# Convolution in tiles of eight taps by 16 channels, spread over the FFN up stage

**Profiler page.** One profiled execution on the slowest core, in us unless ns is written; L12 is line 12 of the kernel. 1 busy time (PEld: TensorE's weight loads), 2 busy tenths in 40 slices (PEclk: granted clock), 3 DMA queues, 4 the chain that ended last, 5 costly groups with the idle time before them and its releaser, 6 DMA issues.

```text
span 3161.5 us, 51362 instructions; the slowest of 8 cores (3141.0 to 3161.5 us)
## 1 busy us (share of the span) xinstructions
PE 2942.9 (93%) x15435; PEld 1362.1 (43%) x15710; DVE 1931.8 (61%) x3113; ACT 1352.4 (43%) x2045; POOL 1274.7 (40%) x1354
## 2 busy tenths in 40 slices
PE   4598777899999999999999999999999999999988
PEld 2244332344444444444444444444444444444433
DVE  4354655653777557764677637765576646774486
ACT  3585246543353425434263424534253433634151
POOL 6134113164343533365243633454332743434142
PEclk9799899999999999999999999999999999999989
DMA  8798898856665769577675767657694766656543
GB/s 274 275 331 295 312 295 301 288 185 207 184 180 174 222 199 208 178 216 193 202 208 158 217 215 198 185 177 198 208 218 165 217 209 183 188 181 166 193 125 139
DMA packets 270621, 669.29 MB, mean 212 GB/s; under 512 B 99984, under 2 KB 130704, under 8 KB 258192
## 3 DMA queue, kind: packets, MB, share of 16 engines
q1 hardware_dynamic: 232368, 535.16, 57.9%
q0 software_dynamic: 24304, 81.01, 7.9%
q10 hardware_dynamic: 13680, 49.81, 4.0%
HBM read 528.29 MB, written 85.46 MB: 194 GB/s over the span
## 4 chain that ended last, share of the span: by engine, by line
PE 75%; DMA 9%; DVE 4%; POOL 4%; issue 3%; ACT 3%; SPq 0%; ACTq 0%; DVEq 0%; POOLq 0%
PE PS L471 35%; PE PS L569 11%; PE PS L778 8%; PE PS L697 6%; DMA Y<-weights 3%; PE PS L712 3%; PE PS L738 3%; PE PS L535 3%; POOL T L1548 2%; DMA RET<-weights 1%; ACT WR L811 1%; PE PS L622 1%; DMA SF<-weights 1%; PE PS L603 1%; PE PS L618 1%
## 5 line engine op out<-in xcount | busy, mean ns | idle before, releaser
L471 PE MATMUL PS<-BA,WR 128*128 128x512 bf16 x3256 | 738.4, 383 | 48.5 <-DVE FR L1118 34.3
L471 PE MATMUL PS<-BB,WR 128*128 128x512 bf16 x3012 | 688.7, 381 | 25.3 <-ACT BB L831 8.4
L1118 DVE SCALAR_TENSOR_TENSOR FR<-PS,PAR,FR 128x511 f32<-128x511 f32 x704 | 508.0, 746 | 74.5 <-ACT ZHT L1072 35.8
L471 PEld LDWEIGHTS PS<-BA,WR 128*128 128x128 bf16 x3328 | 327.2, 99 | 449.4 <-issue 68.2
L471 PEld LDWEIGHTS PS<-BB,WR 128*128 128x128 bf16 x3072 | 299.3, 98 | 377.6 <-issue 30.2
L569 PE MATMUL PS<-WR,BB 128*128 128x512 bf16 x1997 | 448.3, 381 | 7.9 <-DVE XFS L1115 2.7
L1548 POOL TENSOR_TENSOR RET<-FR 128x512 bf16<-128x512 f32 x176 | 224.3, 1274 | 500.0 <-ACT FR L1059 500.0
L1069 ACT ACTIVATE FR<-PS,PAR 128x512 f32<-128x512 f32 x352 | 272.9, 779 | 243.3 <-PE PS L471 214.4
L1548 POOL TENSOR_TENSOR RET<-XFS 128x512 bf16<-128x512 f32 x128 | 160.2, 1272 | 436.7 <-DVE XFS L1115 435.4
L569 PEld LDWEIGHTS PS<-WR,BB 128*128 128x128 bf16 x2048 | 200.4, 98 | 249.6 <-issue 13.9
L778 PE MATMUL PS<-WR,RET 128*128 128x512 bf16 x1290 | 288.0, 382 | 10.7 <-ACT WR L811 8.5
(11 more groups left out here) (154 smaller groups left out, 3620.8 us busy)
## 6 DMA issues: line engine op xcount, KB each, us to landing
WR<-weights_bf SPq DMA_DIRECT2D x651, 512.0 KB, 4.8
weights_bf<-WR ACTq DMA_DIRECT2D x95, 512.0 KB, 10.5
Y<-weights SPq DMA_DIRECT2D x32, 1024.0 KB, 10.5
RET<-weights SPq DMA_DIRECT2D x29, 1024.0 KB, 12.1
h_kept<-T POOLq DMA_DIRECT2D x32, 512.0 KB, 3.7
T<-h_kept SPq DMA_DIRECT2D x32, 512.0 KB, 7.7
GV<-rowvecs POOLq DMA_DIRECT2D x31, 512.0 KB, 6.8
RET<-UM SPq DMA_DIRECT2D x112, 135.0 KB, 6.8
```

Source lines behind the costliest of these rows:

```text
L471: ins = pe.matmul(out, lhsT=W[:, kt, cols], rhs=X[:, kt, :], start=kt == 0, stop=kt == 7)
L1118: return dve.scalar_tensor_tensor(out=out, in0=in0, scalar=scalar, in1=in1, op0=op0, op1=op1)
```

**Starting point.**

| | us |
|---|---|
| time, median of 3 runs | 3157.26 (3153.23 to 3158.05) |
| the profiled execution, time | 3163.09 |
| its span, slowest core | 3161.5 |
| TensorE busy | 2942.9 (93%) |
| VectorE busy | 1931.8 (61%) |
| ScalarE busy | 1352.4 (43%) |
| GpSimd busy | 1274.7 (40%) |

**Computes.**

```python
cv, cg, q, k, v, g, ga, gb = jnp.split(z, SPLIT_IDX, axis=-1)
u = cv * jax.nn.sigmoid(cg)
u = causal_depthwise_conv(u, conv_dw_w[i], conv_dw_b[i])      # 31 taps, 1024 channels
u = jax.nn.silu(layer_norm(u, conv_ln_g[i], conv_ln_b[i]))
y_conv = u @ w_conv_o[i] + b_conv_o[i]
...
a = causal_depthwise_conv(h @ w_ffn_up[i], ffn_dw_w[i], ffn_dw_b[i])
a_gate, a_val = jnp.split(a, 2, axis=-1)
f = (jax.nn.silu(a_gate) * a_val) @ w_ffn_down[i]
```

**Modification.** The convolution's layout becomes eight taps of 16 channels on 128 partitions. Even and odd tokens are kept apart: the 32 output rows of a column group are 2 phases x 16 channels, so a matmul has 256 columns, there are 4 steps, and each feature tile has 2 x 4 x 4 matmuls of 256 columns. The copies are 64 a block, each of 16 partitions x 2,172 bf16 in one run. In blocks 1 to 6 the tile of feature f goes behind the up pair f+3; VectorE empties the bank into `Y32`, ScalarE squares it from SBUF, GpSimd adds it up, inside their FFN loops. The convolution at the end of block 0's FFN and the one at the start stay whole, and ScalarE empties them in halves of 256 columns. The 64 copies are issued ahead of the four chunks of up pairs 2 and 3 (16 ahead of each), all of them behind the last `cv` tile; at the start 40 go out from GpSimd and 24 from ScalarE. The result of the SiLU goes to a tile of its own and 16 further copies a block (`conv_turn`) bring it to the channel order of the output projection. The weights and constants are permuted to match.

```diff
             def conv(b):
                 for f in range(8):
...
+            def conv_tile(b, f, W):
+                key = ("dw", b, f)
+                if f == 0:
+                    if b == 0:
+                        pe.wait_ge(ur0_here, 640)
+                        pe.wait_ge(ur1_here, 384)
+                    else:
+                        pe.wait_ge(ur_here, 1024 * b)
+                bk = take(key)
+                for gg in range(2):
+                    for kq in range(4):
+                        for q in range(4):
+                            g = 2 * q + gg
+                            ins = pe.matmul(bk[32 * q:32 * q + 32, 256 * gg:256 * gg + 256], lhsT=W[:, (f % 2) * 32 + g * 4 + kq, :],
+                                            rhs=UR[:, f, g, 4 * kq:4 * kq + 256], start=kq == 0, stop=kq == 3)
+                ins.then_inc(P.full_sem(key), 1)
...
-                    bk = take(key)
-                    for kq in range(8):
-                        for g in range(4):
-                            ins = pe.matmul(bk[32 * g:32 * g + 32, :], lhsT=W[:, (f % 2) * 32 + g * 8 + kq, :],
-                                            rhs=UR[f // 4][:, f % 4, g, 4 * kq:4 * kq + 512], start=kq == 0, stop=kq == 7)
-                    ins.then_inc(P.full_sem(key), 1)
+                    conv_tile(b, f, W)
...
                             mm8(bk[:], Wu[part], slice(q * 128, (q + 1) * 128), BA).then_inc(P.full_sem(key), 1)
-                if b + 1 < nblk:
-                    conv(b + 1)
+                    if 1 <= b < nblk - 1 and jp >= 3:
+                        if jp % 2 == 1:
+                            Wc = chunk(b + 1, ("cw", (jp - 3) // 2), 64, ("dw", b + 1, jp - 2))
+                        conv_tile(b + 1, jp - 3, Wc)
+                if b == 0:
+                    conv(1)
...
+        def ur_rows(i):
+            g, j = i // 8, i % 8
+            n, lo = 11264 + 2176 * g, 2176 * (j % 2) + j // 2
+            return RX[16 * j:16 * j + 16, n:n + 2172], UM[16 * g:16 * g + 16, lo:lo + 2172]
...
             def conv_out(b, f):
                 key = ("dw", b, f)
+                if b > 1:
+                    if f == 0 and b + 1 < nblk and not first(b + 1):
+                        act.wait_ge(u_kept, nonfirst(b + 1) + 1)
+                    if f >= 2:
+                        act.wait_ge(sq_used, 6 * (b - 2) + max(f - 2, 1))
+                    act.wait_ge(*P.freed(key))
+                    act.activation(out=SQR[:, f % 2, :], in_=Y32[:, f, :], func=AF.Square).then_inc(sq_made, 1)
+                    return
...
                         silu(j - 1)
                     if j % 2 == 1 and j < 16:
                         cast(b, 62 + j - 1)
+                    if 1 <= b < nblk - 1 and j % 2 == 1 and j >= 7:
+                        conv_out(b + 1, (j - 7) // 2)
...
+            def conv_y(b, f):
+                key = ("dw", b, f)
+                dve.wait_ge(*P.full(key))
+                tt2(Y32[:, f, :].rearrange("p (g t) -> p g t", g=2), bank(key)[:].rearrange("p (g t) -> p g t", g=2),
+                    pc("cdb", 2 * f, 2).unsqueeze(2).broadcast_to([128, 2, 256]), ALU.add).then_inc(P.free_sem(key), 1)
...
                     tt2(A[:, :, 0:2], A[:, :, 0:2], CORR[:, :, j, :], ALU.add).then_inc(f_conv, 1)
                     if b == 0 and j % 2 == 1 and j < 16:
                         cast(62 + j)
+                    if 1 <= b < nblk - 1 and j % 2 == 1 and j >= 7:
+                        conv_y(b + 1, (j - 7) // 2)
...
+                    sp.wait_ge(*P.freed(("cv", b, 7)))
+                sp.dma_start(out=ur_rows(i)[0], in_=ur_rows(i)[1]).then_inc(ur_here, 16)
+
+            def conv_turn(b, i):
+                if i == 0:
+                    sp.wait_ge(c_silu, 8 * (b + 1))
+                q, gg, ph = i // 4, i // 2 % 2, i % 2
+                r0, r1 = 32 * q + 16 * gg, 32 * q + 16 * ph
+                sp.dma_start(out=BAF[r0:r0 + 16, 2048 * ph:2048 * ph + 2048],
+                             in_=XFS[r1:r1 + 16, 2048 + 2048 * gg:4096 + 2048 * gg]).then_inc(ba_here, 16)
...
-                if name[0] in ("ug", "uv") and name[1] >= 3 and b + 1 < nblk:
-                    k = 2 * (name[1] - 3) + (name[0] == "uv")
-                    for i in range(2 * k, 2 * k + 2):
+                if name[0] in ("ug", "uv") and name[1] >= 2 and b + 1 < nblk:
+                    k, per = 2 * (name[1] - 2) + (name[0] == "uv"), 18 if b == 0 else 4
+                    for i in range(64 * k // per, min(64 * (k + 1) // per, 64)):
                         shift_copy(b + 1, i)
```

More of the change, by code:

```diff
@@ L100, in _pcol @@
     PCOLS[name] = (sum(v[1] for v in PCOLS.values()), n)
-for _n, _w in [("bg", 16), ("cdw", 256), ("cdb", 8), ("clg", 8), ("clb", 8), ("bco", 8), ("gng", 16),
+for _n, _w in [("bg", 16), ("cdb", 16), ("clg", 16), ("clb", 16), ("bco", 8), ("gng", 16),
                ("fdw", 44 * 3), ("fdb", 44), ("zs", 8), ("epsx", 8), ("invf", 1), ("eps", 1), ("halfpi", 1)]:
@@ L110, in _vec, with _mixed, _conv_taps, _ident @@
     return np.ascontiguousarray(np.asarray(v, np.float32).reshape(-1, 128).T)
+def _mixed(v):
+    a = np.asarray(v, np.float32).reshape(8, 4, 2, 16).transpose(1, 3, 0, 2)
+    return np.stack([a, a], axis=1).reshape(128, 16)
+def _conv_taps(cw):
+    z = np.zeros((1, 1024), np.float32)
+    w = np.concatenate([z, cw, z])
+    j = np.arange(8)[:, None, None]
+    g = np.arange(4)[None, :, None]
+    p = np.arange(2)[None, None, :]
+    a = w[8 * g + j - p + 1].reshape(8, 4, 2, 8, 8, 16)
+    return np.ascontiguousarray(a.transpose(0, 5, 3, 4, 1, 2).reshape(128, 512))
+def _ident():
+    e = np.eye(128, dtype=np.float32)
+    ph = (np.arange(128) // 16) % 2
+    m = (ph[:, None] == ph[None, :]).astype(np.float32) / 1024
+    return np.ascontiguousarray(np.concatenate([e, m], axis=1))
 def _consts():
@@ L145, in _pack_params @@
     put("bg", _vec(np.asarray(inp["b_gate"][0]).reshape(-1)))
[L146 to L151, removed]
+    put("cdb", _mixed(inp["conv_dw_b"][0]))
+    put("clg", _mixed(inp["conv_ln_g"][0]))
+    put("clb", _mixed(inp["conv_ln_b"][0]))
     put("bco", _vec(inp["b_conv_o"][0]))
@@ L235, in build_nc @@
         MK = sb("MK", [128, H, 256], F32)
-        IDB = sb("IDB", [128, 128], BF16)
-        ID4 = sb("ID4", [128, 32], BF16)
-        ONB = sb("ONB", [128, 128], BF16)
+        IDT = sb("IDT", [128, 256], BF16)
+        ID16 = sb("ID16", [128, 16], BF16)
         NEGH = sb("NEGH", [128, 2], F32)
@@ L260, in build_nc @@
         PS = [ps("PS%d" % i, [128, 512], F32) for i in range(8)]
[L262 to L265, removed]
+        IDB, ONB = IDT[:, 0:128], IDT[:, 128:256]
+        RET, XFS = RX[:, 0:23296], RX[:, 23296:33536]
+        SBF = XFS[:, 0:2048].rearrange("p (s d e) -> p s d e", s=2, d=2)
+        XB = XFS[:, 2048:6144].rearrange("p (t c) -> p t c", t=4)
+        BAM = XFS[:, 2048:6144].rearrange("p (g f t) -> p f g t", g=2, f=8)
+        FC = XFS[:, 6144:10240].bitcast(F32).rearrange("p (s t) -> p s t", s=4)
+        BAF = BA[:].rearrange("p f t -> p (f t)")
+        BAV = BAF.rearrange("p (s f t) -> p f s t", s=2, f=8)
+        U = UM[:].rearrange("p (s f i) -> p f s i", s=2, f=8)
+        UA = UM[:].rearrange("p (a i) -> p a i", a=16)
         MIX = UM[:, 0:4096].rearrange("p (f t) -> p f t", f=8)
@@ L276, in build_nc @@
         HID = RET[:, 0:NJ * TB].rearrange("p (j t) -> p j t", j=NJ)
-        URA = RET[:, 11264:11264 + 8640].rearrange("p (s g t) -> p s g t", s=4, g=4)
-        URB = XFS[:, 0:8640].rearrange("p (s g t) -> p s g t", s=4, g=4)
-        UR = [URA, URB]
+        UR = RX[:, 11264:11264 + 17408].rearrange("p (g f t) -> p f g t", g=8, f=8)
+        UMF = UM[:, 0:4096].bitcast(F32).rearrange("p (n t) -> p n t", n=4)
+        SQR, YSU, QSU = UMF[:, 0:2, :], UMF[:, 2, :], UMF[:, 3, :]
+        YSBU, QSBU = UM[:, 0:512], UM[:, 512:1024]
+        CDW = RET[:, 20480:21504].bitcast(F32)
+        IDS = RET[:, 21504:21568]
         A2 = FR[:].rearrange("p (s a) t -> p s a t", s=4)
@@ L304, in build_nc @@
         CWB = FRB.rearrange("p (n c) -> p n c", c=32)
+        CWS = FRB.rearrange("p (n c) -> p n c", c=16)
+        MEAN, RSTD = ST[:, 0, 0:256], ST[:, 1, 0:256]
         ZH = ZHT[:, :].rearrange("p (c t) -> p c t", c=44)
@@ L357, in build_nc @@
         cg_made, halo_u = sem("cg_tanh"), sem("halo_u")
-        ur0_here = [sem("ur0_here%d" % i) for i in range(2)]
-        ur_here = [sem("ur_here%d" % i) for i in range(2)]
+        ur0_here, ur1_here, ur_here, ba_here = sem("ur0_here"), sem("ur1_here"), sem("ur_here"), sem("conv_out_turned")
+        sq_used, sq_made = sem("square_used"), sem("square_made")
         ys_made, qs_made = sem("conv_y_sum"), sem("conv_square_sum")
@@ L542, in conv_stats @@
                     pe.wait_ge(qs_made, b)
-                    for kind, X in (("m", YSB), ("e", QSB)):
+                    for kind, X in (("m", YSB if b == 1 else YSBU), ("e", QSB if b == 1 else QSBU)):
                         key = (kind, b)
```

(113 more changed lines are left out.)

79 lines of the change are left out of this document (36 added, 43 removed).

**Predicted.** The prediction took TensorE to set the pace where the change acts. Six blocks of 5.5 - 1.5 - 1.5 us (convolution saving, chain, copy stall) made 15 us less: 3142 us, range 3105 to 3205.

**After the run.** Slower: a run takes 7.4% more time than it did.

The changed kernel is slower: the ratio to the kernel before is 1.0736 (95% interval 1.0643 to 1.083), which on 3156.8 us is 232 us more. In some executions the cores of one die run at a lower clock and take longer: two such are left out of the ratio, but one of 3415.89 us is in it, while the two without that took 3377.3 and 3372.81 us, 3375 us on average and 218 us more than before. The page of its profiled execution (time 3377.3 us, slowest core) begins as follows.

The account below looks back on a forecast made before the run.

Parts of the forecast that it names:

- the price of a copy: SyncE's copies ahead of chunks in the up stage: 0.1 to 0.35 us each, 1 to 2 us of stall a block.
- The prediction's other side: Up pairs 2 and 3: copies cost 0.5 to 0.6 us, chunks late, about 3220 us; chance of slower 0.35.
- TensorE's saving in the convolution: Convolution matmuls: half the columns, same number; 7.1 us a block if time halves, 5.5 us counted.
- The chain of VectorE and ScalarE: Up stage: a tile adds 0.7 us to VectorE, ScalarE's square waits; 1.5 us a block may come through.
- At the start: Start and block 0: ScalarE, with four halves a tile, paces behind block 0's convolution; no saving counted at either.

**Why the prediction was wrong.**

Main cause: SyncE spends 0.62 us on issuing every copy, and the change put 64 of them, 16 ahead of each of four chunks of weights that TensorE uses up in 3.46 us apiece. The chunks left 10.5 to 10.7 us apart; TensorE stood 24.8 us in the last of the six blocks concerned (154.4 us in the whole run), and ran its next matmuls below the full clock (a granted clock of 0.61 while it stood and 0.78 just behind). Two runs show it. With this number and placing of copies put into the kernel before, and nothing else, that kernel took 1.0552 times its time (174 us, where the change cost 218 to 232). With the copies of the changed kernel spread over 18 chunks and the convolution back behind the up stage, it took 1.0104 times the time before.

- The step that failed is the price of a copy: "the new copies have an eighth of the rows, so I expect 0.1 to 0.35 us each", and from it 1 to 2 us of stall a block. The trace of before had two copies in 1.24 us, 0.62 us each, and I scaled that with the rows. It does not scale: 0.62 us for 16 partitions of one run of 4,344 bytes, 0.63 us for half that length, 0.64 us for 32 partitions of two runs. The stall was 24.8 us in the block read, not 1 to 2. The prediction's other side (0.5 to 0.6 us each, TensorE standing 10 to 20 us in each of six blocks, about 3220 us) named the mechanism, but at too small a price. Its own figures are 60 to 120 us, 3217 to 3277 us before any saving, of which it took the low end, and the range stopped at 3205; the clock was not in it.
- TensorE's saving in the convolution was forecast as 5.5 us a block, and it is there. The up stage with its convolution is 5.5 us a block shorter than before where the convolution stands whole behind it (510.5 against 543.5 us in six blocks), and 5.6 us shorter in the changed kernel than in the kernel before with the same crowding (689.8 against 723.5 us). In the changed kernel a tile of 32 matmuls takes 0.99 us from its start to the next matmul where it took 1.73, 31 ns a matmul, so 124 ns for four column groups side by side. The Trainium skill, "TensorE: Matmul & The Clock Gate", section "Back-to-back issue gap", gives the gap behind one isolated matmul of 256 columns as 262 cycles, at 2.4 GHz an estimate of 109 ns; the trace has four side by side in little more than that.
- The chain of VectorE and ScalarE was forecast to let through 1.5 us a block. The embedding stage behind the up stage grew by 5.3 us a block, from 17.5 to 22 to 23 us, and it did not grow where the kernel before got the crowding alone. In the changed kernel a pair with a tile takes VectorE 9.1 us against TensorE's 8.0, since ScalarE's square waits for VectorE's eviction and ScalarE's next accumulate comes behind it. So VectorE ended its up stage 9.7 us behind TensorE instead of 3.7. The changed kernel's timeline shows one turn of it (start us, us, engine, line):

```profile
2946.80 0.69 DVE L1186 TENSOR_TENSOR Y<-PS,PAR 128x512 f32<-128x512 f32 x1
...
2947.59 0.63 ACT L903 ACTIVATE UM<-Y 128x512 f32<-128x512 f32 x1 [3.10 <-DVE Y L1186]
2948.12 0.76 ACT L1138 ACTIVATE FR<-PS,PAR 128x512 f32<-128x512 f32 x1
...
2949.05 2.99 DVE L1189 SCALAR_TENSOR_TENSOR FR<-PS,PAR,FR 128x511 f32<-128x511 f32 x4 [1.56 <-ACT ZHT L1141]
...
2955.91 0.69 DVE L1186 TENSOR_TENSOR Y<-PS,PAR 128x512 f32<-128x512 f32 x1
```

  In the kernel before, VectorE's wait for the same small pass of ScalarE was 0.24 us:

```profile
2740.35 2.26 DVE L1118 SCALAR_TENSOR_TENSOR FR<-PS,PAR,FR 128x511 f32<-128x511 f32 x3 [0.24 <-ACT ZHT L1072]
```

  Now it is 1.56 us, and TensorE meets the lag as banks that are not free: in the last of these embedding stages it idled 2.8 us ahead of the embedding products and 1.2 us ahead of the matmul of the means, nearly all of it until a pass of VectorE was done. This is read from the trace; no run had the interleaving without any crowding. With the convolution whole behind the up stage the embedding stage is as long for another reason (ScalarE's four reads a tile, and GpSimd's sums, for which the matmul of the means waited 2.91 us). Either way nearly all of the 5.5 us that TensorE saves is given back while the tiles are emptied and summed.
- At the start nothing was counted; block 0 ended 28.1 us later on the slowest core (644.1 against 616.0 us), and 33 us later by the median of the eight cores. All 64 copies now wait for the last gated tile, where before half of them went out four tiles earlier. The changed kernel's timeline at the start:

```profile
69.19 20.10 POOL L1796 DMA_DIRECT2D RX<-UM  x40 [7.41 <-DVE UM L1189]
...
125.53 6.92 PE L561 MATMUL PS<-RX,FR 128*32 128x256 bf16 x164 [57.83 <-DMA RX<-UM]
```

  And one window of it (length; busy us and count of PE, PEld, DVE, ACT and POOL; granted clock, DMA share and GB/s):

```profile
90.00:125.00 35.00, 0.00 (x0) 0.00 (x0) 0.00 (x0) 4.77 (x4) 0.00 (x0) 0.50 1.02 306
```

  TensorE waited 57.8 us for them in one piece; before it waited 17.8 and 23.3 us with half a convolution between. Here it is not the issue that binds: the last of the 64 copies had gone out at 89.3, and in the 35 us behind it the DMA engines were busy at a share of 1.02. Two other runs kept the changed start and block 0 as they are, one with 28 copies of each later block moved to GpSimd and one with the convolution whole behind the up stage; they ended block 0 at 643.7 and 643.6 us. Which part of the start costs how much was only read from the traces, not tried; the cores of one execution differ there by up to 21 us.

**What to carry to other kernels.**

Count the DMA issues between two loads that an engine is waiting for, multiply by the queue's measured us per issue, and compare with what the engine takes for one load: a queue that works in order turns many small copies into late weights. In these runs splitting a copy in two doubled its price in the queue, however small the halves. And matmul time taken out of a stage is only won if the engines that empty its banks, and the stage behind, can give up as much.

**What was not expected of the hardware.**

- The issue of a copy on SyncE's queue took 0.62 to 0.64 us back to back for 33.9, 67.5, 67.9 and 135 KB, with DMA shares of 0.31, 0.5 to 0.6, 0.85 and about 1. Some took longer: up to 0.83 us for 135 KB in the kernel before, and 0.64 to 0.85 us for 67.9 KB where GpSimd issued copies beside it and the share was 0.81 to 1.03. The Trainium skill, "DMA: Bandwidth & Descriptors", section "Issuing engines are not separate DMA queues", says that issuing from several engines saves only the sequencer's time, "usually small relative to the DMA itself". Here it was 0.62 us beside a median of 2.9 us to landing, and 64 in a row made it the bound; moving 28 of them to another queue saved about 43 us. The section "Rules for kernel authors" there advises to coalesce small transfers, those under 64 KB being mostly overhead. The halved copies of 33.9 KB agree, as half the bytes cost the same issue; but 67.9 and 135 KB cost it as well.
- The long copies keep the DMA engines busier than their bytes suggest: with runs of 4,344 bytes out of 16 partitions a share of 0.85 at 157 GB/s, with copies of nearly the same size in runs of 1,080 bytes out of 32 partitions 0.53 to 0.58 at 142 to 154 GB/s, and with the long runs cut in two 0.31 at 80 GB/s. These figures include the chunks of weights that came beside them. I can't say why.
- TensorE's standstill of 12 us went with a mean granted clock of 0.61 and cost another 1.4 to 2.1 us in the next 32 matmuls. A shorter one did not cost less: with copies on two queues it stood 5.95 and 4.01 us, and the 32 matmuls behind took 10.01 and 9.82 us instead of 7.08.
